# Spreading the mLSTM decay and bound rows over 128 partitions: from selector products and copies to a DRAM scratch read back by the ACT queue

## The chip, the cores and the metric

The kernel runs on one core of one Trainium2 chip. The metric is device time in microseconds (us) of one execution, from one launch that does the whole step; smaller is better. The profile is one further execution, recorded by the hardware profiler.

## The reference, cut to what matters

The reference is one inference step of a two-layer decoder trunk. Each layer has two token mixers, an mLSTM (matrix memory) with four heads of width 128 and a sparse attention, merged by gates and followed by a SwiGLU channel mixer. There are 512 prompt tokens and 8 sequences of 4 new tokens, 544 columns in all. The change lies in the mLSTM heads:

```python
F = jnp.cumsum(fc, axis=-1)
a = ic - F
mt = F + jnp.maximum(m[..., None], lax.cummax(a, axis=a.ndim - 1))
logD = jnp.where(tril, a[..., None, :] + (F - mt)[..., :, None], -jnp.inf)
S = jnp.einsum('bhtd,bhsd->bhts', qc, kc) * jnp.exp(logD)
inter = jnp.exp(m[..., None] + F - mt)
num = jnp.einsum('bhts,bhse->bhte', S, vc) + inter[..., None] * jnp.einsum('bhtd,bhde->bhte', qc, C)
den = jnp.sum(S, axis=-1) + inter * jnp.einsum('bhtd,bhd->bht', qc, n)
h = num / jnp.maximum(jnp.abs(den), jnp.exp(-mt))[..., None]
```

Per head, three rows over the tokens are wanted on all 128 partitions: the decay `F - mt` (544 values), the bound `exp(-mt)` of the denominator (544), and `inter` (32, the new tokens alone). They are computed on 4 partitions, one per head.

## The kernel before, in words

The work is one long program per layer, with semaphores between five engines (PE, ACT, DVE, POOL, SP). SP streams 512 KB weight units through a ring of four; ACT and DVE split each into a high and a low part, and PE multiplies both. This goes on through the whole kernel, in `product3`, `sweep` and `fill`.

In a layer, the input products come first, then convolution, then the gate rows: DVE computes the rows on 4 partitions (`rows_ready`), ACT takes four exponentials of them (lines 1440 to 1443, `wexp_ready`). Beside them PE makes the eight q and k products of the heads (`mq`, `mk`, line 947), which ACT evicts in order (line 1447); a PSUM bank pair comes free only with ACT's copy, and there are four pairs. PE then turns two gate rows into columns (`aw`, line 957) and makes the token-major keys (`kw`, line 967), which DVE scales and evicts (line 1799).

Then come the heads, NK = 20 steps per layer, five per head: four blocks of 128 prompt tokens (j = 0 to 3) and one step for the new tokens (j = 4). In a step, PE makes the scores (`scores`, line 990), ACT makes the decay matrix E by exponentials (lines 1509 and 1510) of the spread row `gbc` and of its masked block `gmask`, which DVE adds up in `masked` (line 1814), DVE multiplies scores and E into St (line 1861), and PE multiplies St by the values and by ones (`numden`, lines 1004 and 1005). To give PE work in between, each step but the last of a head carries a `fill`: 24 matmuls of a weight product for later (lines 1050 to 1052). All of this order is written by hand, engine by engine.

The rows are spread in `spread`, twice per head. On PE (lines 971 to 982) a selector `sel4` of 4 by 128 times a row gives 128 equal rows in PSUM banks 6 and 7, first for the decay, then for the bound and `inter`. On ACT (lines 1453 to 1462) three copies bring them to SBUF as `gbc`, `inter` and `enm`. The second product waits until the first is copied. For head 0, PE does the first before `fill(0)` and the second behind it, and it waits before the first one until all four bank pairs are drained (`drained`, line 1057), that is for DVE's last `kw` eviction. For the other heads both lie around the fill of the step j = 2 of the head before. The state update `new_state` uses the same banks 6 and 7, and DVE's addition in `new_states` frees them (`head_fin`, line 1827).

```python
            for a in range(2):
                mm = pe.matmul(ps[:, 6 + a, 0:NHALF], sel4[0:MH, h, :], r[:, a * NHALF:(a + 1) * NHALF],
                               start=True, stop=True)
```

Of the kernel before, what the change touches and what calls it, by code (L numbers as in the profile page):

```python
# [9 lines left out]
ALU = mybir.AluOpType  # L10
# [83 lines left out]
def columns(spec):  # L94
    at, out = 0, {}
    for name, width in spec:
# [16 lines left out]
CORE, CORE_W = columns([("gbc", 2 * N), ("enm", 3 * N), ("int", 2 * NS), ("E", 2 * 512), ("St", 2 * 512),  # L113
# [33 lines left out]
             "rows_ready": 1, "kws_copied": 1, "wexp_ready": 1, "bc_done": 8, "bc_ready": 8, "ms_done": 20, "gm_ready": 20, "e_ready": 20,  # L147
# [7 lines left out]
def build_step(nc, xT_in, W_in, small_in, const_in, c0_in, pages_in, table_in, win_in, cwin_in,  # L155
               y_out, fm_out, raw_out, knew_out, tm_out, u_out, pC_out, pn_out, m_out, sC_out, oldwin_out, x_kept):
    with ExitStack() as ctx:
# [123 lines left out]
        gbc = cut(CORE, "gbc", "p (a n) -> p a n", a=2)  # L281
        enm = cut(CORE, "enm", "p (a n) -> p a n", a=3)
        inter = cut(CORE, "int", "p (a n) -> p a n", a=2)
# [114 lines left out]
        bc_done = sem("bc_done")  # L398
        bc_ready = sem("bc_ready")
# [277 lines left out]
        def gpsimd_layer(pool, layer):  # L677
# [50 lines left out]
            for h in range(MH):  # L728
                if h == 2:
                    pool.wait_ge(fill_free, since(layer, fill_free, FILL["pc", 0] + 1))  # L730
                    pool.dma_start(pC_out[layer], pCs.rearrange("p h e -> p (h e)")).then_inc(mix_stored, 16)
                pool.wait_ge(bc_ready, since(layer, bc_ready, 2 * h + 2))
                pool.wait_ge(c0_landed[h % 2], since(layer, c0_landed[h % 2], 16 * (h // 2 + 1)))
                pool.wait_ge(nd_done, since(layer, nd_done, (h + 1) * (TT + 1)))
                C = Cst[:, h % 2]
                dec = per_seq(inter[:, h % 2, :])[:, :, DECT - 1:DECT]
                pool.tensor_tensor(C, C, bc(dec, [P, DECB, MD]), ALU.mult).then_inc(c_decayed, 1)
                if h + 1 < MH:
                    values_by_seq(h + 1)
                pool.wait_ge(head_fin, since(layer, head_fin, h + 1))  # L740
                pool.dma_start(sC_out[layer, h],
                               Cst[:, h % 2, :, :].rearrange("p b e -> p (b e)")).then_inc(cstored, 16)
                if h + 2 < MH:
                    pool.wait_ge(cstored, since(layer, cstored, 16 * (h + 1)))
                    load_c0(h + 2)
# [64 lines left out]
        def tensor_layer(pe, layer):  # L810
# [160 lines left out]
            def spread(h, which):  # L971
                x = 2 * h + which
                if x >= 1:
                    pe.wait_ge(bc_ready, since(layer, bc_ready, x))
                r = row(G_) if which == 0 else row(EN_)
                for a in range(2):
                    mm = pe.matmul(ps[:, 6 + a, 0:NHALF], sel4[0:MH, h, :], r[:, a * NHALF:(a + 1) * NHALF],
                                   start=True, stop=True)
                if which == 1:
                    mm = pe.matmul(ps[:, 6, NHALF:NHALF + NS], sel4[0:MH, h, :], introw, start=True, stop=True)  # L980
                mm.then_inc(bc_done, 1)

# [35 lines left out]
            def new_state(h):  # L1018

                pe.wait_ge(vb_ready, since(layer, vb_ready, h + 1))  # L1020
                pe.wait_ge(bc_ready, since(layer, bc_ready, min(2 * h + 4, 2 * MH)))
# [322 lines left out]
        def scalar_layer(act, layer):  # L1344
# [98 lines left out]
            act.activation(introw, introw, ACT.Exp).then_inc(wexp_ready, 1)  # L1443
            for h in range(MH):
# [5 lines left out]
            act.wait_ge(u_stored, since(layer, u_stored, 16))  # L1450
            read_out(layer, act, ("aw", 0))

            def spread(h):
                if h >= 2:
                    act.wait_ge(head_fin, since(layer, head_fin, h - 1))
                if h >= 3:
                    act.wait_ge(num_ready, since(layer, num_ready, h - 2))
                act.wait_ge(bc_done, since(layer, bc_done, 2 * h + 1))
# [33 lines left out]
            spread(0)  # L1492
            for k in range(NK):
# [7 lines left out]
                if j == 3 and h + 1 < MH:  # L1501
# [4 lines left out]
                if j < TT:  # L1506
                    if j < TT - 1:
                        act.wait_ge(bc_ready, since(layer, bc_ready, 2 * h + 1))
# [167 lines left out]
        def vector_layer(dve, layer):  # L1676
# [117 lines left out]
            ins.then_inc(pair_free[q % 4], 1)  # L1794
            for i in range(TT):
                done(("kw", i))
# [8 lines left out]

            dve.wait_ge(const_landed, 16)

            def masked(k):
                h, j = divmod(k, TT + 1)
                dve.wait_ge(bc_ready, since(layer, bc_ready, 2 * h + 1))  # L1810
                if k >= 2:
                    dve.wait_ge(e_ready, since(layer, e_ready, k - 1))
                if j < TT:
                    dve.tensor_tensor(gmask[:, k % 2, :], gbc[:, h % 2, j * P:(j + 1) * P], con("sneg"), ALU.add).then_inc(gm_ready, 1)
                else:
                    dve.tensor_tensor(gmask[0:NS, k % 2, 0:NS], gbc[0:NS, h % 2, SEQ:N], con("m32")[0:NS, :], ALU.add).then_inc(gm_ready, 1)
# [25 lines left out]
            masked(0)  # L1842
            masked(1)
            for k in range(MH * (TT + 1)):
                h, j = divmod(k, TT + 1)
                if j == 0:
# [3 lines left out]
                    dve.wait_ge(bc_ready, since(layer, bc_ready, 2 * h + 2))  # L1850
# [30 lines left out]
                if j == TT:  # L1881

                    dve.wait_ge(nd_done, since(layer, nd_done, (h + 1) * (TT + 1)))
                    parts = ((ps[:, 3, :], enm[:, h % 3, 0:SEQ]), (ps[:, 4, NS:2 * NS], enm[:, h % 3, SEQ:N]))
# [502 lines left out]
```

## Time and profile before

| | |
|---|---|
| median of 3 runs | 1994.31 us (1988.74 to 1999.93) |
| the profiled execution, its own time | 1996.8 us |
| its span, first to last instruction | 1995.1 us |
| mean granted TensorE clock | 0.978 of full speed |
| PE busy | 1934.7 us (97%) |
| DVE busy | 997.6 us (50%) |
| ACT busy | 678.8 us (34%) |
| POOL busy | 107.3 us (5%) |
| bytes moved by DMA | 180.88 MB, mean 91 GB/s |

A timeline row gives the start, the duration from first to last instruction of the row, engine, line, operation, tiles and count; in brackets the engine's idle time before it and the instruction that ended that. An fp32 matmul shows as two matmul instructions, and neighbouring ones overlap, so the distance between two starts tells what PE spends, not the duration. The heads of the two layers lie at about 101 to 226 us and 1085 to 1213 us of the span.

### The profile page before, as it was taken

The numbers are of one execution on the slowest core, as the hardware profiler recorded it, in microseconds if no ns is written. First come the engines' busy times: TensorE is split into PE (matmuls) and PEld (weight loads), VectorE is DVE, ScalarE is ACT, GpSimd is POOL, SyncE is SP. The second block draws the span as 40 slices with busy tenths as digits, with TensorE's granted clock in tenths as the row PEclk, the third lists the DMA queues.
The fourth block names the chain that finished last, engine by engine and source line by source line (L and its number), as shares of the span: only waits on it lengthen the run. The fifth ranks groups of instructions, "written<-read, shape, count | busy, mean of one in ns | idle before, by whom it ended". The sixth has DMA issues, their size and how long they took to land. (4 is left out here: it accounts for less than half of the span.)

```text
span 1995.1 us, 34659 instructions
## 1 busy us (share of the span) xinstructions
PE 1934.7 (97%) x14490; PEld 1774.2 (89%) x14490; DVE 997.6 (50%) x1728; ACT 678.8 (34%) x1325; POOL 107.3 (5%) x167
## 2 busy tenths in 40 slices
PE   8999999999999999999999999999999999999996
PEld 7778887669999999999987888876799999999996
DVE  7434556754455442444474256567444654334434
ACT  3523326663233221222235223367522422212221
POOL 0011211000000000000001012200000000000000
PEclk9998989999999999999999999999999999999998
DMA  6202344003322223222241123620133222222221
GB/s 231 63 33 69 109 149 167 22 23 99 116 86 85 86 94 99 85 94 87 64 164 43 43 80 98 208 99 22 47 109 102 85 90 91 85 86 95 86 85 45
DMA packets 48956, 180.88 MB, mean 91 GB/s; under 512 B 6714, under 2 KB 6746, under 8 KB 48226
## 3 DMA queue, kind: packets, MB, share of 16 engines
q1 hardware_dynamic: 40178, 142.71, 21.3%
q0 software_dynamic: 8624, 35.96, 5.6%
q8 instruction: 116, 1.90, 0.4%
q14 instruction: 38, 0.31, 0.0%
HBM read 165.83 MB, written 16.94 MB: 92 GB/s over the span
## 5 line engine op out<-in xcount | busy, mean ns | idle before, releaser
L862 PE MATMUL ps<-xh,late_w 128*128 128x272 f32 x3328 | 557.4, 288 | 1.8 <-ACT slab L1571 1.8
L1704 DVE TENSOR_TENSOR late_w<-ring,late_w 128x1024 fp32r<-128x1024 f32 x180 | 220.7, 1226 | 556.8 <-ACT late_w L1375 556.8
L862 PEld LDWEIGHTS ps<-xh,late_w 128*128 128x128 f32 x3328 | 469.9, 188 | 2.3 <-issue 2.1
L1375 ACT CAST late_w<-ring 128x1024 fp32r<-128x1024 f32 x180 | 188.5, 1047 | 632.5 <-PE ps L862 632.5
L862 PE MATMUL ps<-xl,late_w 128*128 128x272 f32 x1664 | 343.1, 288 | 0.0
L862 PEld LDWEIGHTS ps<-xl,late_w 128*128 128x128 f32 x1664 | 261.5, 189 | 0.0
L862 PE MATMUL ps<-ah,late_w 128*128 128x272 f32 x1408 | 234.7, 288 | 0.0
L862 PEld LDWEIGHTS ps<-ah,late_w 128*128 128x128 f32 x1408 | 198.8, 188 | 0.0
L862 PE MATMUL ps<-mh,late_w 128*128 128x272 f32 x576 | 98.9, 289 | 0.0
L1050 PE MATMUL ps<-xh,fill_w 128*128 128x272 f32 x256 | 85.0, 332 | 0.8
L1544 ACT ACTIVATE slab<-ps,stat 128x31 f32<-128x31 f32 (+5 forms) x204 | 84.1, 445 | 4.7 <-PE ps L1147 4.5
L1554 ACT ACTIVATE slab<-slab,stat 128x128 f32<-128x128 f32 (+4 forms) x140 | 69.1, 550 | 46.7 <-DVE stat L2004 46.4
L1292 PE MATMUL ps<-xh,fill_w 128*128 128x272 f32 x256 | 83.1, 325 | 0.0
L862 PEld LDWEIGHTS ps<-mh,late_w 128*128 128x128 f32 x576 | 82.3, 188 | 0.1
L862 PE MATMUL ps<-al_first,late_w 128*128 128x272 f32 x384 | 79.3, 288 | 0.0
L1051 PE MATMUL ps<-xl,fill_w 128*128 128x272 f32 x256 | 78.7, 308 | 0.0
L1052 PE MATMUL ps<-xh,fill_w 128*128 128x272 f32 x256 | 78.6, 307 | 0.0
L1294 PE MATMUL ps<-xh,fill_w 128*128 128x272 f32 x256 | 76.1, 297 | 0.0
L1293 PE MATMUL ps<-xl,fill_w 128*128 128x272 f32 x256 | 76.0, 297 | 0.0
L1292 PEld LDWEIGHTS ps<-xh,fill_w 128*128 128x128 f32 x256 | 50.8, 198 | 26.5 <-issue 25.6
L888 PE MATMUL ps<-xT,ring 128*128 128x272 f32 x256 | 62.0, 404 | 8.8 <-DVE ring L1674 8.8
L888 PEld LDWEIGHTS ps<-xT,ring 128*128 128x128 f32 x256 | 50.2, 197 | 19.5 <-DVE ring L1674 8.8
(343 smaller groups left out, 3275.2 us busy)
## 6 DMA issues: line engine op xcount, KB each, us to landing
ring<-in_W SPq DMA_DIRECT2D x258, 512.0 KB, 3.5
slab<-in_pages POOLq DMA_DIRECT2D x64, 128.0 KB, 2.5
slab<-in_c POOLq DMA_DIRECT2D x8, 512.0 KB, 5.4
out_sC<-slab POOLq DMA_DIRECT2D x8, 512.0 KB, 3.0
slab<-in_win POOLq DMA_DIRECT2D x2, 2048.0 KB, 9.1
out_oldwin<-in_cwin POOLq DMA_DIRECT2D x2, 2016.0 KB, 14.3
xT<-in_xT SPq DMA_DIRECT2D x8, 272.0 KB, 6.0
xT<-in_xT POOLq DMA_DIRECT2D x8, 272.0 KB, 3.5
```

The source lines that it names most:

```text
L862: mm = pe.matmul(out[:, a, :], w[:, k * P:(k + 1) * P], x[:, a * NHALF:(a + 1) * NHALF], start=start, stop=stop)
L888: mm = pe.matmul(out[:, a, :], w[:, k, :], xT[:, k, a * NHALF:(a + 1) * NHALF], start=(k == 0), stop=(k == KC - 1))
L1050: pe.matmul(ps[:, 5, 0:NHALF], wh[:, w], xh[:, c, cols], start=(c == 0), stop=False)
L1051: pe.matmul(ps[:, 5, 0:NHALF], wh[:, w], xl[:, c, cols], start=False, stop=False)
L1052: mm = pe.matmul(ps[:, 5, 0:NHALF], wl[:, w], xh[:, c, cols], start=False, stop=(c == KC - 1))
L1292: pe.matmul(ps[:, 0, 0:NHALF], wh[:, w], xh[:, k, cols], start=(k == 0), stop=False)
L1293: pe.matmul(ps[:, 0, 0:NHALF], wh[:, w], xl[:, k, cols], start=False, stop=False)
L1294: mm = pe.matmul(ps[:, 0, 0:NHALF], wl[:, w], xh[:, k, cols], start=False, stop=(k == KC - 1))
L1375: act.copy(hi, ring[:, u % RING, 0:hi.shape[1]]).then_inc(wh_ready, 1)
L1544: ins = act.activation(part(prob(k), k, r), part(score(k), k, r), ACT.Exp, bias=stat[:, k % 3, r:r + 1], accum_out=stat[:, 3 + k % 3, r:r ...
L1554: ins = act.activation(part(prob(k), k, r), part(prob(k), k, r), ACT.Copy, scale=stat[:, 8 + k % 3, r:r + 1])
L1704: dve.tensor_tensor(lo, ring[:, u % RING, 0:hi.shape[1]], hi.bitcast(F32), ALU.subtract).then_inc(wl_ready, 1)
```

## The change

The three rows are stored to a DRAM tensor, `spread_kept`, as soon as ACT's exponentials are done, by three DMAs that ACT issues (4 partitions each). When they have landed, ACT issues per head two DMAs that read one head's row back with a partition step of zero, 128 partitions of 576 values (`gbc` and `inter` in one tile now) and of 544 (`enm`). For head 0 this stands in ACT's order behind the evictions of the first `mq` and `mk`; for the other heads at j = 2 of the head before, where for heads 2 and 3 ACT waits for `head_fin`. PE's selector products and ACT's copies are gone. `fill(0)` now comes right after `scores(0)`; the wait for the drained banks moves behind it and `scores(1)`. DVE does `masked(0)` and `masked(1)` ahead of the last of its four `kw` evictions. `new_state` of heads 1 to 3 waits for the `head_fin` before it.

```diff
+            act.wait_ge(wexp_ready, since(layer, wexp_ready, 1))
+            act.dma_start(spread_kept[layer, :, 0:N], row(G_)).then_inc(rows_kept, 16)
+            act.dma_start(spread_kept[layer, :, N:N + NS], introw).then_inc(rows_kept, 16)
+            act.dma_start(spread_kept[layer, :, N + NS:SPREAD_W], row(EN_)).then_inc(rows_kept, 16)
+            def spread(h):
+
+                if h >= 2:
+                    act.wait_ge(head_fin, since(layer, head_fin, h - 1))
+                act.dma_start(gbc_int[:, h % 2, :], bc(spread_kept[layer, h:h + 1, 0:N + NS], [P, N + NS])).then_inc(g_landed, 16)
+                if h >= 1:
+                    act.wait_ge(en_landed, since(layer, en_landed, 16 * h))
+                if h >= 3:
+                    act.wait_ge(num_ready, since(layer, num_ready, h - 2))
+                act.dma_start(enm[:, h % 3, :], bc(spread_kept[layer, h:h + 1, N + NS:SPREAD_W], [P, N])).then_inc(en_landed, 16)
+
             for h in range(MH):
                 for name, dst, scale in (("mq", qm, 1.0), ("mk", km, MD ** -0.5)):
                     out, free = done((name, h))
                     act.activation(halves(dst[:, h, :]), out, ACT.Copy, scale=scale).then_inc(free, 1)
+                if h == 0:
+                    act.wait_ge(u_stored, since(layer, u_stored, 16))
+                    act.wait_ge(rows_kept, since(layer, rows_kept, 48))
+                    spread(0)
...
-            def spread(h):
...
-                act.copy(halves(gbc[:, h % 2, :]), ps[:, 6:8, 0:NHALF]).then_inc(bc_ready, 1)
-                act.wait_ge(bc_done, since(layer, bc_done, 2 * h + 2))
-                act.copy(inter[:, h % 2, :], ps[:, 6, NHALF:NHALF + NS])
-                act.copy(halves(enm[:, h % 3, :]), ps[:, 6:8, 0:NHALF]).then_inc(bc_ready, 1)
...
-                if j == 3 and h + 1 < MH:
+                if j == 2 and h + 1 < MH:
                     spread(h + 1)
...
             read_out(layer, pe, ("kw", 0))
             scores(0)
-            drained(group(layer, ("k", 2)))
-            spread(0, 0)
+            read_out(layer, pe, ("mk", MH - 1))
             fill(0)
-            spread(0, 1)
             for k in range(NK):
                 h, j = divmod(k, TT + 1)
                 if k + 1 < NK:
                     scores(k + 1)
-                last = j == 2 and h + 1 < MH
-                if last:
-                    if h >= 1:
-                        pe.wait_ge(head_fin, since(layer, head_fin, h))
-                    spread(h + 1, 0)
                 if k and k in FILL_AT:
                     fill(k)
-                if last:
-                    spread(h + 1, 1)
+                if k == 0:
+                    drained(group(layer, ("k", 2)))
...
+            dve.wait_ge(const_landed, 16)
             for i in range(TT):
+                if i == TT - 1:
+                    masked(0)
+                    masked(1)
                 done(("kw", i))
...
-            masked(0)
-            masked(1)
...
+    spread_kept = nc.dram_tensor("spread_kept", (DEPTH, MH, SPREAD_W), F32, kind="Internal").ap()
```

In PE's order, from the last `kw` product (line 967) to the products of the first step. Before (line 977 is the selector product, 980 that of `inter`, 1050 to 1052 the fill):

```order
L967 MATMUL ps<-small,slab 128x128 x3
L990 MATMUL ps<-slab 128x512 [waits pair_free0]
L977 MATMUL ps<-acc,const 128x272 [waits pair_free2,pair_free3,pair_free1,pair_free0]
L977 MATMUL ps<-acc,const 128x272
L1050 MATMUL ps<-xh,fill_w 128x272 [waits wl_ready]
...
L977 MATMUL ps<-slab,const 128x272 [waits bc_ready]
L977 MATMUL ps<-slab,const 128x272
L980 MATMUL ps<-slab,const 128x32
L990 MATMUL ps<-slab 128x384
L1004 MATMUL ps<-slab 128x512 [waits st_ready]
```

And in the change (981 is now the scores, 1042 to 1044 the fill, 995 the values product):

```order
L970 MATMUL ps<-small,slab 128x128 x3
L981 MATMUL ps<-slab 128x512 [waits pair_free0]
L1042 MATMUL ps<-xh,fill_w 128x272 [waits wl_ready,pair_free2]
...
L1044 MATMUL ps<-xh,fill_w 128x272
L981 MATMUL ps<-slab 128x384
L995 MATMUL ps<-slab 128x512 [waits pair_free3,pair_free2,st_ready,pair_free1,pair_free0]
```

The five selector matmuls are gone, and the wait for the drained banks stands behind the fill and the second scores. The same five are missing once per head, 40 matmuls in all.

In ACT's order, from the last exponential of the rows on. Before (line 1447 evicts the q and k products, 1459 to 1462 copy the spread rows):

```order
L1443 ACTIVATE slab<-slab 4x32
L1447 ACTIVATE slab<-ps 128x544 [waits pair_done] x8
L1459 COPY slab<-ps 128x544 [waits pair_free3,bc_done,u_stored,pair_done]
L1461 COPY slab<-ps 128x32 [waits bc_done]
L1462 COPY slab<-ps 128x544
```

And in the change (1428 is that exponential, 1447 still the evictions):

```order
L1428 ACTIVATE slab<-slab 4x32
L1430 DMA spread_kept<-acc 4x544 [waits wexp_ready]
L1431 DMA spread_kept<-slab 4x32
L1432 DMA spread_kept<-slab 4x544
L1447 ACTIVATE slab<-ps 128x544 [waits pair_done] x2
L1437 DMA slab<-spread_kept 128x576 [waits rows_kept,u_stored]
L1442 DMA slab<-spread_kept 128x544
L1447 ACTIVATE slab<-ps 128x544 [waits pair_done] x6
```

Three DMA issues now stand ahead of the eight evictions, and a wait for the three stores with two more issues stands behind the second of them.

## Rows read from the trace of the kernel before

**Rows 1.** The page, part 1: busy time, share of the span, instructions.
```profile
PE 1934.7 (97%) x14490; PEld 1774.2 (89%) x14490; DVE 997.6 (50%) x1728; ACT 678.8 (34%) x1325; POOL 107.3 (5%) x167
```

**Rows 2.** Waits of PE, 84 to 226 us: waiter, releaser, total us, times, longest.
```profile
PE ps L1004 <- DVE slab L1861: 1.5, 1, 1.5
PE ps L977 <- DVE slab L1799: 1.1, 1, 1.1
```

**Rows 3.** Timeline of PE, layer 0, `scores(0)` to the first values product.
```profile
101.26 1.02 PE L990 MATMUL ps<-slab 128*128 128x512 f32 x2
103.38 1.15 PE L977 MATMUL ps<-acc,const 4*128 4x272 f32 x4 [1.09 <-DVE slab L1799]
104.46 0.39 PE L1050 MATMUL ps<-xh,fill_w 128*128 128x272 f32 x1
...
107.69 1.18 PE L977 MATMUL ps<-slab,const 4*128 4x272 f32 x4
...
108.94 0.91 PE L990 MATMUL ps<-slab 128*128 128x384 f32 x2
111.32 1.12 PE L1004 MATMUL ps<-slab 128*128 128x512 f32 x2 [1.47 <-DVE slab L1861]
```

**Rows 4.** Timeline of PE, layer 0, the two products for head 1.
```profile
118.17 1.18 PE L977 MATMUL ps<-acc,const 4*128 4x272 f32 x4
119.28 0.39 PE L1050 MATMUL ps<-xh,fill_w 128*128 128x272 f32 x1
...
122.51 1.18 PE L977 MATMUL ps<-slab,const 4*128 4x272 f32 x4
...
123.76 0.48 PE L1004 MATMUL ps<-slab 128*128 128x256 f32 x1
```

**Rows 5.** Timeline of ACT and PE, layer 0, the q and k products.
```profile
91.18 0.21 ACT L1443 ACTIVATE slab<-slab 4x32 f32<-4x32 f32 x1
91.41 3.44 ACT L1447 ACTIVATE slab<-ps 128x544 f32<-128x544 f32 x6
...
92.09 3.93 PE L947 MATMUL ps<-slab,small 128*128 128x272 f32 x16 [1.06 <-ACT slab L1447]
...
95.96 0.71 PE L957 MATMUL ps<-const,sq 4*128 4x4 f32 x10
```

**Rows 6.** One DMA issue of SP by its line: duration ns min/median/max, first and last start.
```profile
L670 SPq DMA_DIRECT2D table<-in_table x1: 348/348/348, 9.5 to 9.5; - x1
```

**Rows 7.** DMA issues by line: count, KB each, median us from issue to landing.
```profile
xT<-in_xT POOLq DMA_DIRECT2D x8, 272.0 KB, 3.5
...
out_u<-slab POOLq DMA_DIRECT2D x2, 118.0 KB, 7.8
...
out_pn<-nstat POOLq DMA_DIRECT2D x2, 18.0 KB, 2.5
out_m<-rstd POOLq DMA_DIRECT2D x2, 8.5 KB, 1.8
```

**Rows 8.** Timeline of DVE, layer 0, `kw` evictions and `masked`.
```profile
99.03 4.20 DVE L1799 TENSOR_SCALAR slab<-ps,awt 128x128 f32<-128x128 f32 x16
105.39 1.59 DVE L1814 TENSOR_TENSOR slab<-slab,const 128x128 f32<-128x128 f32 x2 [2.16 <-ACT slab L1459]
...
110.58 0.69 DVE L1861 TENSOR_TENSOR slab<-ps,slab 128x512 f32<-128x512 f32 x1 [0.38 <-ACT slab L1510]
```

**Rows 9.** Timeline of DVE and PE, layer 0, state addition and a values product behind it.
```profile
143.98 1.21 DVE L1827 TENSOR_TENSOR slab<-slab,ps 128x1024 f32<-128x1024 f32 x1
...
156.02 0.70 PE L1004 MATMUL ps<-slab 128*128 128x256 f32 x2
```

**Rows 10.** Stretches: PE, PEld, DVE, ACT, POOL busy; PEclk (granted clock), DMA share, GB/s.
```profile
84.00:112.00 28.00, 24.38 (x137) 19.19 (x136) 10.48 (x34) 13.42 (x28) 5.97 (x6) 1.00 0.00 1
164.00:172.00 8.00, 8.00 (x35) 7.12 (x36) 4.87 (x12) 2.06 (x5) 1.91 (x1) 0.57 0.16 50
1088.00:1104.00 16.00, 14.53 (x58) 10.93 (x57) 4.03 (x10) 3.77 (x10) 4.90 (x5) 0.68 0.00 0
```

More of the change, by code:

```diff
@@ L280, in build_step @@
         pCs = cut(CORE, "pC", "p (h e) -> p h e", h=MH)
-        gbc = cut(CORE, "gbc", "p (a n) -> p a n", a=2)
+        gbc_int = cut(CORE, "gbc", "p (a n) -> p a n", a=2)
+        gbc = gbc_int[:, :, 0:N]
         enm = cut(CORE, "enm", "p (a n) -> p a n", a=3)
-        inter = cut(CORE, "int", "p (a n) -> p a n", a=2)
+        inter = gbc_int[:, :, N:N + NS]
         Et = cut(CORE, "E", "p (a n) -> p a n", a=2)
@@ L397, in build_step @@
         wexp_ready = sem("wexp_ready")
-        bc_done = sem("bc_done")
-        bc_ready = sem("bc_ready")
+        rows_kept = sem("rows_kept")
+        g_landed = sem("g_landed")
+        en_landed = sem("en_landed")
         ms_done = sem("ms_done")
@@ L731, in gpsimd_layer @@
                     pool.dma_start(pC_out[layer], pCs.rearrange("p h e -> p (h e)")).then_inc(mix_stored, 16)
-                pool.wait_ge(bc_ready, since(layer, bc_ready, 2 * h + 2))
+                pool.wait_ge(g_landed, since(layer, g_landed, 16 * (h + 1)))
                 pool.wait_ge(c0_landed[h % 2], since(layer, c0_landed[h % 2], 16 * (h // 2 + 1)))
@@ L969, in tensor_layer @@
                 mm.then_inc(pair_done, 1)
[L971 to L981, printed above, removed]
             def scores(k):
@@ L1020, in new_state @@
                 pe.wait_ge(vb_ready, since(layer, vb_ready, h + 1))
-                pe.wait_ge(bc_ready, since(layer, bc_ready, min(2 * h + 4, 2 * MH)))
+                if h >= 1:
+                    pe.wait_ge(head_fin, since(layer, head_fin, h))
                 pe.wait_ge(kws_copied, since(layer, kws_copied, 1))
@@ L1507, in scalar_layer @@
                     if j < TT - 1:
-                        act.wait_ge(bc_ready, since(layer, bc_ready, 2 * h + 1))
+                        act.wait_ge(g_landed, since(layer, g_landed, 16 * (h + 1)))
                         act.activation(Et[:, k % 2, P:SEQ - j * P], gbc[:, h % 2, (j + 1) * P:SEQ], ACT.Exp, bias=awt[:, j, 0, h:h + 1])
@@ L1794, in vector_layer, with masked @@
             ins.then_inc(pair_free[q % 4], 1)
+            def masked(k):
+                h, j = divmod(k, TT + 1)
+                dve.wait_ge(g_landed, since(layer, g_landed, 16 * (h + 1)))
+                if k >= 2:
+                    dve.wait_ge(e_ready, since(layer, e_ready, k - 1))
+                if j < TT:
+                    dve.tensor_tensor(gmask[:, k % 2, :], gbc[:, h % 2, j * P:(j + 1) * P], con("sneg"), ALU.add).then_inc(gm_ready, 1)
+                else:
+                    dve.tensor_tensor(gmask[0:NS, k % 2, 0:NS], gbc[0:NS, h % 2, SEQ:N], con("m32")[0:NS, :], ALU.add).then_inc(gm_ready, 1)
+            dve.wait_ge(const_landed, 16)
             for i in range(TT):
+                if i == TT - 1:
+                    masked(0)
+                    masked(1)
                 done(("kw", i))
@@ L1804, in vector_layer @@
                     read_out(layer, dve, (name, h))
[L1806 to L1816, printed above, removed]
             def new_states(h):
@@ L1849, in vector_layer @@
                         dve.wait_ge(nd_done, since(layer, nd_done, h * (TT + 1)))
-                    dve.wait_ge(bc_ready, since(layer, bc_ready, 2 * h + 2))
+                    dve.wait_ge(g_landed, since(layer, g_landed, 16 * (h + 1)))
                     link(dve.tensor_tensor(qi[:, 0, :], qm[:, h, SEQ:N], inter[:, h % 2, :], ALU.mult))
@@ L1883, in vector_layer @@
                     dve.wait_ge(nd_done, since(layer, nd_done, (h + 1) * (TT + 1)))
+                    dve.wait_ge(en_landed, since(layer, en_landed, 16 * (h + 1)))
                     parts = ((ps[:, 3, :], enm[:, h % 3, 0:SEQ]), (ps[:, 4, NS:2 * NS], enm[:, h % 3, SEQ:N]))
@@ L2354 @@
     x_kept = nc.dram_tensor("x_kept", (P, KC, N), F32, kind="Internal").ap()
+    spread_kept = nc.dram_tensor("spread_kept", (DEPTH, MH, SPREAD_W), F32, kind="Internal").ap()
     oap = {n: nc.dram_tensor("out_" + n, s, F32, kind="ExternalOutput").ap() for n, s in outs.items()}
-    build_step(nc, *args, *(oap[n] for n in ("y", "fm", "raw", "knew", "tm", "u", "pC", "pn", "m", "sC", "oldwin")), x_kept)
+    build_step(nc, *args, *(oap[n] for n in ("y", "fm", "raw", "knew", "tm", "u", "pC", "pn", "m", "sC", "oldwin")), x_kept, spread_kept)
     got = run_bass_kernel_spmd(nc, [ins], core_ids=[0]).results[0]
```

15 lines of the change are left out of this document (5 added, 10 removed).

## The prediction

> **What bounds the kernel now.** I read the page first: PE is busy for 97% of the span and the next engine, DVE, for half of it [rows 1]. So whatever is taken off PE's own sequence counts, unless another engine is then late. Next I asked for PE's waits in the stretch that the change touches, 84 to 226 us: there are three of over a microsecond, two at the start of the heads [rows 2] and one at the q and k products ahead of them [rows 5]. Layer 1 has the same three, with the same lengths. Everywhere else in the heads PE runs from one instruction into the next; there its path sets the end. Third, the timeline of PE shows what a selector product costs: not the duration of the row, since matmuls overlap, but the distance to the start of the work behind it [rows 3, 4].
>
> **The selector products.** For heads 1 to 3 the first pair runs from 118.17 us to the fill's start at 119.28 us, 1.11 us; the second, with `inter`, from 122.51 to 123.76 us, 1.25 us [rows 4]. Both lie on PE's path with no wait beside them: 2.36 us per head, 3 heads, 7.08 us per layer. For head 0 the same pieces are 104.46 - 103.38 = 1.08 us and 108.94 - 107.69 = 1.25 us [rows 3], 2.33 us per layer.
>
> **The waits of head 0.** PE waits 1.09 us for DVE's last `kw` eviction before the first selector product, and 1.47 us for St before the first values product [rows 2, 3]. The second wait is a chain: copy of the bound on ACT, exponentials, St at 110.58 us [rows 8]. In the change that chain starts from a landed DMA, early enough (below), and the drain is asked for only behind the fill. Both waits go: 2.56 us per layer.
>
> **What ACT's new issues cost.** This is the price on the other side. ACT's exponentials end at 91.39 us, and its first eviction follows at 91.41 us; PE waits 1.06 us for it [rows 5]. Now three DMA issues come first. No row shows an issue by ACT; the nearest is one by SP, 0.35 us [rows 6]. Its bounds are nothing (if ACT's compute runs beside them) and twice as much. I take 0.35 us: the issues end near 92.5 us, the first eviction at 93.2 us, the second at 93.7 us. Then ACT stands until the stores have landed. A store of the same 4x544 shape took 1.8 us, so landing near 94.3 us; two more issues to 95.0 us; the third eviction ends at 95.7 us. PE's last two products, which need that bank pair, start then and take two of the 0.97 us that the row of four gives (95.96 - 92.09 = 3.87 us), so the `aw` product comes at 97.66 instead of 95.96 us: 1.70 us later, per layer. All behind it on PE (`aw`, `kw`, `scores(0)`) is later by as much.
>
> The smallest store has runs of 128 bytes. In the trace, `out_u` with runs of 236 bytes (59 values) took 7.8 us for 118 KB, while 18 KB in runs of 144 bytes took 2.5 us [rows 7]: the cost goes by the number of runs. Four runs should cost next to nothing. I keep 1.8 us and hold 7.8 us as the upper bound; 1.8 us is what the nearest shape shows. The Trainium skill (DMA: Bandwidth & Descriptors, Specifications) says that below 512 bytes the engines read, modify and write; the `out_u` row agrees, and if that were a price per transfer, the layer would be 6.0 us later.
>
> **What must be there in time.** PE reaches the first values product at 102.96 (scores, shifted by 1.70) + 1.03 (scores: 103.38 - 1.09 - 101.26) + 3.23 (fill) + 0.91 (`scores(1)`) = 108.13 us, against 111.32 [rows 3]: 3.19 us earlier, which is 2.33 + 2.56 - 1.70. By then DVE must have St. The broadcast is issued at 94.3 us; 272 KB land in 3.5 us [rows 7], so near 98 us. DVE reaches `masked(0)` after three quarters of its `kw` work, 99.03 + 1.70 + 3.15 = 103.9 us, six microseconds later. Two `masked` (0.56 us), the last `kw` (1.05 us), two small products and St (0.69 us) end near 106.7 us, 1.4 us ahead of PE. The first `masked` took over a microsecond beside POOL's additions [rows 8]; one such slowdown still fits.
>
> **Edits at nothing.** The copies taken from ACT and 16 of the 22 issues given to it lie beside PE's fills. For heads 2 and 3 ACT now waits for `head_fin` one step earlier, ahead of the exponentials of that step. For head 2 that is the addition that ends at 143.98 + 1.21 = 145.19 us; with two issues and the exponentials, St is there near 147 us, and the values product that wants it stood at 156.02 us [rows 9], 2.4 us earlier in the change (153.7 us). The cover is 6 us of fills; if it were gone, each us of a later addition would cost PE one. The 16 broadcasts move 4.6 MB beside 181 MB; the DMA engines are idle up to the first broadcast and at 16% in a stretch between heads [rows 10].
>
> **The clock.** In layer 1 the stretch with the two waits of head 0 was granted 0.68 of the clock for 16 us, part of it at 1.2 GHz, which costs 5.1 us; the same place in layer 0 kept 1.00 [rows 10]. Before the fall PE had stood for the waits of rows 2. These waits go, but the one at the evictions grows from 1.06 to some 2.3 us, with 0.5 us more at the next pair. A fall after it would cost as 164 to 172 us does, 8 times 0.43 or 3.4 us, or half that. I take the 5.1 us of layer 1 as gained and one half fall of 1.7 us in each layer as lost: -1.7 us. Bounds: -5.1 and +6.8 us.
>
> **Sum.** Two layers of 7.08 + 3.19 = 10.27 us are 20.5 us, with the clock 22.2 us. The profiled execution took 1996.8 us, so 1974.6 us; the median of the runs stands 2.5 us below it, and against that I forecast **1972 us**.
>
> **The rivals.**
> - *Stores land late.* If they take `out_u`'s 7.8 us, ACT stands 6.0 us longer in front of the evictions, and PE with it: 1972 + 12 = 1984 us. For: a write to DRAM that must be confirmed, three of them on one new queue. Against: no other transfer is under way there [rows 10].
> - *The clock falls after the longer wait* fully in both layers, and layer 1 falls as it did: 1994.3 - 20.5 + 6.8 = 1981 us. For: layer 1 shows falls after shorter waits [rows 10]. Against: the wait of 1.06 us at the same place was followed by none. The Trainium skill (TensorE: Matmul & The Clock Gate, HAM oscillation) says that a stream broken by a wait on data in each round runs cold again each time; layer 1 agrees and layer 0 doesn't.
> - *The broadcast is slow*, and the kernel slower than before. All 16 DMA engines read one 2304-byte row eight times each, which the trace doesn't show. Head 0 tolerates about 11 us from issue to landing (94.3 us to DVE's turn and the 1.4 us in hand), heads 2 and 3 about 13 us (issue near 146 us; DVE would stand in front of the St that PE wants a fill and two values products, some 6 us, behind 153.7 us). At a landing of T us a layer loses T - 11 + 2(T - 13) and has 10.3 us in hand: the balance turns at T near 15.8 us. At 20 us it is 9 + 14 - 10.3 = 12.7 us lost per layer, 2020 us. Against: transfers of this size land in 3.5 us.
> - *The gain is not passed on.* The attention behind the heads could be bound by page loads on POOL. But these are released by the heads' own last scores, so they move along; if not, 1994 us.
> - *More than forecast.* ACT's issues cost nothing and no fall follows: 1994.3 - 20.5 - 3.4 - 5.1 = 1965 us.
>
> **How the numbers follow.** The forecast has 0.66 (1967 to 1979 us by what the clock does), late stores 0.12, the clock 0.10, more than forecast 0.06, no gain 0.03, the slow broadcast 0.03. The range, 1963 to 1985 us, takes in the first four and leaves out some 0.1, with the spread of the runs of before (11 us between lowest and highest). What a measurement can tell from no change is 0.5%, 10 us: 1984.3 us is that border. Below it lie the forecast, the clock, the better case and half of late stores: 0.88. Same: 0.09, the other half and no gain. Slower: 0.03.
>
> **What would show it.** Right: no selector matmul, PE's distance from `scores(0)` to the first values product near 5.2 us instead of 10.06, the waits of rows 3 gone, heads 1 to 3 shorter by 2.4 us each, the wait at the evictions (line 947 in the old numbering) of 2 to 3 us. Wrong: a wait of PE for St or for the drained banks that ends in a landing; evictions held up by more than 4 us; a PE path as much shorter, with the clock giving it back.

## The result, and the profile of the changed kernel

The changed kernel takes **1961.26 us** (median of 4 runs, 1959.23 to 1966.47) against 1994.17 us of the kernel before, measured beside it (4 runs, 1988.74 to 1999.93): a ratio of 0.9838, 95% interval 0.9819 to 0.9857. Measured again in a later group, it took 1964.35 us (5 runs) at a ratio of 0.9856 (0.9836 to 0.9877). It is faster, by 30 to 33 us. The forecast was 1972 us, a gain of 22 us, with a range from 1963 us up: the first time lies just below that range, the later one just inside it. The profiled execution has a span of 1960.3 us, a granted clock of 0.982 and a time of its own of 1962.01 us.

The page, part 1, after the change (compare [rows 1]):

```profile
PE 1903.5 (97%) x14410; PEld 1752.6 (89%) x14410; DVE 996.8 (51%) x1728; ACT 669.9 (34%) x1301; POOL 107.4 (5%) x167
```

PE has 80 matmul instructions fewer (40 matmuls), is busy 31.2 us less, and still fills 97% of the span. It remains the bound.

PE's waits from 84 to 226 us (waiter, releaser, total us, times, longest), as [rows 2] before:

```profile
PE ps L950 <- ACT slab L1447: 2.3, 1, 2.3
PE ps L1020 <- DVE slab L1882: 0.4, 1, 0.4
```

Both waits of [rows 2], for St and for the drained banks, are gone. The wait at the evictions (line 950 is 947 of before) has grown from the 1.06 us of [rows 5] to 2.3 us. The second row, 0.4 us, belongs to a state update, where PE waited 0.5 us before.

The timeline of PE at head 0 (scores, fill, scores of the next step, values product), as [rows 3]:

```profile
102.54 1.02 PE L981 MATMUL ps<-slab 128*128 128x512 f32 x2
103.00 0.69 PE L1042 MATMUL ps<-xh,fill_w 128*128 128x272 f32 x1
...
106.42 0.81 PE L981 MATMUL ps<-slab 128*128 128x384 f32 x2
107.07 1.02 PE L995 MATMUL ps<-slab 128*128 128x512 f32 x2
```

From `scores(0)` to the first values product PE now needs 4.53 us instead of 10.06, and it runs from one instruction into the next.

The same at the place of the two products for head 1, as [rows 4] (line 981 scores, 1042 and 1044 fill, 995 values, 996 ones; these rows are still head 0's work):

```profile
113.51 0.38 PE L981 MATMUL ps<-slab 128*128 128x128 f32 x2
113.65 0.37 PE L1042 MATMUL ps<-xh,fill_w 128*128 128x272 f32 x1
...
116.62 0.29 PE L1044 MATMUL ps<-xh,fill_w 128*128 128x272 f32 x1
116.75 0.59 PE L995 MATMUL ps<-slab 128*128 128x256 f32 x2
117.18 0.59 PE L996 MATMUL ps<-slab,ones 128*128 128x256 f32 x2
```

ACT and PE at the q and k products, as [rows 5] (ACTq are ACT's DMA issues; 1430 to 1432 the stores, 1437 and 1442 the broadcasts of head 0, 1447 the evictions, 960 `aw`):

```profile
91.03 0.21 ACT L1428 ACTIVATE slab<-slab 4x32 f32<-4x32 f32 x1
91.27 0.52 ACTq L1430 DMA_DIRECT2D spread_kept<-acc  x1
91.83 0.25 ACTq L1431 DMA_DIRECT2D spread_kept<-slab  x1
92.11 0.31 ACTq L1432 DMA_DIRECT2D spread_kept<-slab  x1
92.47 1.14 ACT L1447 ACTIVATE slab<-ps 128x544 f32<-128x544 f32 x2 [1.23 <-issue]
93.14 4.16 PE L950 MATMUL ps<-slab,small 128*128 128x272 f32 x16 [2.26 <-ACT slab L1447]
93.64 0.36 ACTq L1437 DMA_DIRECT2D slab<-spread_kept  x1
94.03 0.45 ACTq L1442 DMA_DIRECT2D slab<-spread_kept  x1
94.53 3.44 ACT L1447 ACTIVATE slab<-ps 128x544 f32<-128x544 f32 x6 [0.92 <-PE ps L950]
...
97.24 0.71 PE L960 MATMUL ps<-const,sq 4*128 4x4 f32 x10
```

The three issues put 1.23 us between the last exponential and the first eviction, near the forecast (1.1 us). The stores cost nothing beyond that: the second eviction ends at 92.47 + 1.14 = 93.61 us, and the broadcast, which waits for all three stores, issues at 93.64 us. So they had landed within 1.53 us of the last issue. This trace has no record of their landing itself; where POOL issues the same stores (experiment 3), they land in 1.6 to 1.8 us. The Trainium skill (DMA: Bandwidth & Descriptors, Anatomy of one DMA) gives a DMA issued by POOL a fixed cost of some 2 us, most of it the confirmed write to the target memory. The stores of experiment 3 stay a little below that figure, and the last one that ACT issues here is below it by 0.5 us or more.

DMA issues by line: count, KB each, median us from issue to landing.

```profile
slab<-spread_kept ACTq DMA_DIRECT2D x8, 288.0 KB, 3.6
...
slab<-spread_kept ACTq DMA_DIRECT2D x8, 272.0 KB, 4.9
```

A broadcast of one row to 128 partitions lands nearly like an ordinary transfer of that size ([rows 7] had 3.5 us for 272 KB): head 0's two take 3.4 and 3.7 us, and the longest of the sixteen, at head 3 of layer 0, 5.7 us. That head 0's are early is seen on DVE, as in [rows 8] (1792 `masked`, 1804 the last of the `kw` evictions, 1852 St):

```profile
103.41 0.47 DVE L1792 TENSOR_TENSOR slab<-slab,const 128x128 f32<-128x128 f32 x2
103.81 1.11 DVE L1804 TENSOR_SCALAR slab<-ps,awt 128x128 f32<-128x128 f32 x4
...
105.16 0.68 DVE L1852 TENSOR_TENSOR slab<-ps,slab 128x512 f32<-128x512 f32 x1
```

`masked` runs without a wait, and St is done at 105.84 us, 1.23 us before PE takes it at 107.07 us.

Stretches after the change (columns as in [rows 10]):

```profile
84.00:112.00 28.00, 25.74 (x153) 20.97 (x153) 10.34 (x36) 12.32 (x25) 6.01 (x6) 1.00 0.14 43
1068.00:1084.00 16.00, 16.00 (x101) 13.29 (x100) 7.42 (x23) 4.92 (x12) 5.49 (x5) 1.00 0.22 68
```

The second row holds head 0 of layer 1, which now starts some 17 us earlier. The clock there is full, where [rows 10] had 0.68 from 1088 to 1104 us.

**Where the time went.** I compared the starts of the same matmul in both traces. To take the clock out, I subtracted what the granted clock had lost in either trace up to that point (length of each half-clock stretch, times a half, also where PE stood).

| us, both layers | forecast | measured in the two profiles |
|---|---|---|
| head 0, from the first q product to its first values product | 6.4 | 4.1 + 3.7 = 7.8 |
| products of heads 1 to 3, from there to the third values product of head 2 | 14.2 | 8.6 + 8.7 = 17.3 |
| elsewhere, in steps of a few tenths | 0 | 1.2 |
| sum at equal clock | 20.5 | 26.3 |
| clock | 1.7 | 8.5 |
| span | 22.2 | 34.8 |

So the equal-clock gain is 5.8 us above the forecast, and the clock adds more than forecast. One profile of each kernel says little about the clock, though, and the experiments take that up.

### The profile page after: what moved, and what is told of

Read it like the earlier page. It is cut to its first block, busy times and chain, and to the rows that moved or that the text cites. A ratio compares the mean times of both kernels' runs of the same rounds, so it can differ in the third digit from the quotient of the medians.

```text
span 1960.3 us, 34501 instructions
## 1 busy us (share of the span) xinstructions
PE 1903.5 (97%) x14410; PEld 1752.6 (89%) x14410; DVE 996.8 (51%) x1728; ACT 669.9 (34%) x1301; POOL 107.4 (5%) x167
## 4 chain that ended last, share of the span: by engine, by line
PE 89%; DVE 5%; ACT 3%; DMA 1%; issue 1%; ACTq 0%; SPq 0%; DVEq 0%; POOLq 0%
PE ps L865 57%; PE ps L891 3%; PE ps L1132 2%; PE ps L1042 2%; PE ps L1113 2%; PE ps L1043 2%; PE ps L1044 2%; PE ps L1277 2%; PE ps L1150 2%; PE ps L1219 1%; PE ps L1278 1%; PE ps L1279 1%; PE ps L981 1%; PE ps L995 1%; PE ps L918 1%
```

## The experiments

The theory going in was that PE's path got shorter by the products and by the waits of head 0, less the price of ACT's issues, and that the products were worth more than I had read off. The rival was that the surplus is clock: products that use 4 of the array's 128 rows, or the waits, had kept it low, and removing them raised it.

**1. The products put back, unread.** PE computes the selector products again at nearly the old places, and nothing reads them; the rows still come from DRAM.

```diff
+            def again(h, which):
+                r = row(G_) if which == 0 else row(EN_)
+                for a in range(2):
+                    pe.matmul(ps[:, 6 + a, 0:NHALF], sel4[0:MH, h, :], r[:, a * NHALF:(a + 1) * NHALF],
+                              start=True, stop=True)
+                if which == 1:
+                    pe.matmul(ps[:, 6, NHALF:NHALF + NS], sel4[0:MH, h, :], introw, start=True, stop=True)
...
+                if last:
+                    if h >= 1:
+                        pe.wait_ge(head_fin, since(layer, head_fin, h))
+                    again(h + 1, 0)
                 if k and k in FILL_AT:
                     fill(k)
+                if last:
+                    again(h + 1, 1)
                 if k == 0:
                     drained(group(layer, ("k", 2)))
+                    again(0, 0)
+                    again(0, 1)
```

> The changed kernel with the selector products issued again on PE at (nearly) their old places, their results read by nobody; the DMA path stays. Net of the clock, the theory that a product costs the whole distance from the instruction ahead of it to the one behind it (2.75 us per head in the comparison of the two traces) expects 8 x 2.75 = 22 us more than the changed kernel; the step of the prediction (2.36 us per head) expects 18.9 us more. On the clock: if the falls of before came from the waits at the start of the heads, the granted clock stays near the changed kernel's 0.982 (some 36 us lost); if they came from products on 4 of 128 rows, it goes back to before's 0.978 (some 44 us lost). Time near 1982 us by the first and no change of clock, near 1991 us by products and clock together.

Measured: 1986.92 us (10 runs, 1984.91 to 1988.71), ratio to before 0.9968 (0.9953 to 0.9983). Most of the gain is gone. In the trace, at equal clock, this kernel ends 22.7 us behind the changed one: 2.26 and 2.25 us of it come at head 0 of the two layers, 8.2 and 8.4 us at heads 1 to 3, and the rest outside the heads. Its timeline of PE at head 0 (977 and 980 the products, 1003 the values):

```profile
107.02 0.81 PE L989 MATMUL ps<-slab 128*128 128x384 f32 x2
107.76 1.18 PE L977 MATMUL ps<-acc,const 4*128 4x272 f32 x4
108.78 1.08 PE L977 MATMUL ps<-slab,const 4*128 4x272 f32 x4
109.70 0.30 PE L980 MATMUL ps<-slab,const 4*128 4x32 f32 x2
109.93 1.13 PE L1003 MATMUL ps<-slab 128*128 128x512 f32 x2
```

From the scores to the values product it takes 109.93 - 107.02 = 2.91 us, where the changed kernel needs 107.07 - 106.42 = 0.65 us. At head 0, where the two products stand side by side, they cost 2.26 us; at heads 1 to 3, where each stands alone beside a fill, 16.6 us over six heads, 2.77 us per head, not the 2.36 that I took. Of the two sums expected, 22 and 18.9 us, the first is borne out. The granted clock of this kernel was 0.981 to 0.982 in all ten runs. It did not go back to the 0.977 to 0.980 that half of the runs of before have, so the products alone are not what held the clock down there.

**2. The drain asked for first again.** The order at head 0 is put back on PE and DVE, without the products.

```diff
-            read_out(layer, pe, ("mk", MH - 1))
+            drained(group(layer, ("k", 2)))
             fill(0)
...
-                if k == 0:
-                    drained(group(layer, ("k", 2)))
...
             for i in range(TT):
-                if i == TT - 1:
-                    masked(0)
-                    masked(1)
                 done(("kw", i))
...
+            masked(0)
+            masked(1)
```

> The changed kernel with its reordering at head 0 undone: PE waits for the drained banks ahead of the first fill again, and DVE does the two masked blocks behind all of its key evictions. PE should stand some 1.4 us there per layer, 2.8 us in all, net of the clock. If that wait is what made the clock fall in layer 1 of before, the lost clock grows by 1.7 to 5 us (mean clock 0.981 to 0.980); if the falls come from elsewhere, the clock stays at 0.982 and the time is near 1964 us.

Measured: 1968.85 us (4 runs, 1965.46 to 1969.79), ratio 0.9871 (0.9841 to 0.9901). The timeline of PE at head 0 shows the wait that came back:

```profile
103.17 1.02 PE L981 MATMUL ps<-slab 128*128 128x512 f32 x2
105.39 0.37 PE L1042 MATMUL ps<-xh,fill_w 128*128 128x272 f32 x1 [1.20 <-DVE slab L1799]
...
108.49 0.81 PE L981 MATMUL ps<-slab 128*128 128x384 f32 x2
109.13 1.02 PE L995 MATMUL ps<-slab 128*128 128x512 f32 x2
```

It stands in both layers. From the first q product to `fill(0)` this kernel needs 1.77 us more in layer 0 and 1.76 us in layer 1, the wait and some 0.6 us of switching around it. But the fill then takes 108.49 - 105.39 = 3.10 us instead of 3.42, and by the first values product 1.4 us is left in either layer, as expected. So 2.9 of the 7.8 us of head 0 come from the order alone. In all this trace ends 5.5 us later at equal clock; the other 2.6 us lie nearly all outside the heads, and I can't assign them. Two profiles of one kernel end 1.6 us apart (experiment 6). No fall of the clock followed that wait in layer 1, though before a fall stood behind it: the wait does not by itself bring the fall.

**3. The stores issued by POOL**, and the broadcast of head 0 by ACT only behind the sixth eviction.

```diff
+            pool.dma_start(spread_kept[layer, :, 0:N], row(G_)).then_inc(rows_kept, 16)
...
+            pool.dma_start(spread_kept[layer, :, N:N + NS], introw).then_inc(rows_kept, 16)
+            pool.dma_start(spread_kept[layer, :, N + NS:SPREAD_W], row(EN_)).then_inc(rows_kept, 16)
...
-            act.dma_start(spread_kept[layer, :, 0:N], row(G_)).then_inc(rows_kept, 16)
-            act.dma_start(spread_kept[layer, :, N:N + NS], introw).then_inc(rows_kept, 16)
-            act.dma_start(spread_kept[layer, :, N + NS:SPREAD_W], row(EN_)).then_inc(rows_kept, 16)
...
-                if h == 0:
+                if h == 2:
```

> The three stores issued by POOL instead of ACT, and the broadcast of head 0 issued by ACT behind the evictions of head 2. The wait of PE at the first evictions should fall from 2.26 us back to before's 1.06 us and the second one of 0.39 us go: 1.6 us per layer, 3.2 us in all, near 1958 us. If the landing of the broadcast were near its limit, the later issue would show as a wait of DVE at the masked block and the gain would be less.

Measured: 1959.75 us (4 runs, 1954.82 to 1961.24), ratio 0.9824 (0.9792 to 0.9856). ACT's first eviction follows its last exponential at once, and PE's wait is again what it was in [rows 5]:

```profile
91.75 3.44 ACT L1446 ACTIVATE slab<-ps 128x544 f32<-128x544 f32 x6
...
92.42 3.93 PE L953 MATMUL ps<-slab,small 128*128 128x272 f32 x16 [1.06 <-ACT slab L1446]
```

The stores' own landing is on record here (DMA issues by line: count, KB each, median us from issue to landing); the smallest, with runs of 128 bytes, lands no later than the large ones:

```profile
spread_kept<-slab POOLq DMA_DIRECT2D x2, 0.5 KB, 1.6
spread_kept<-slab POOLq DMA_DIRECT2D x2, 8.5 KB, 1.8
```

The price of ACT's issues is read from the distance between the first q product and `aw` on PE: 8.76 and 8.75 us before the change (layers 0 and 1), 10.19 and 9.99 us in the changed kernel, and here 8.76 us in both. The first q product before (line 947) and in the changed kernel (950):

```profile
87.20 3.83 PE L947 MATMUL ps<-slab,small 128*128 128x272 f32 x16
```

```profile
87.05 3.83 PE L950 MATMUL ps<-slab,small 128*128 128x272 f32 x16
```

So the five issues cost 1.43 and 1.24 us, and moving them gives all of it back. Nearly all of it is the three stores': PE's wait shrinks by 1.2 us in layer 0 and 1.0 in layer 1, and the two broadcasts account for the 0.23 us by which the row behind it was longer (4.16 us against 3.93). Of the 2.7 us the medians show 1.5 to 4.6, by which of the two measurements of the changed kernel they are held against.

**4. DVE evicts the first four q and k products**, ACT the last four; the stores stay with ACT.

```diff
-            for h in range(MH):
+            for h in range(2, MH):
...
-                if h == 0:
+                if h == 2:
...
+            for h in range(2):
+                for name, dst, scale in (("mq", qm, 1.0), ("mk", km, MD ** -0.5)):
+                    out, free = done((name, h))
+                    dve.tensor_scalar(halves(dst[:, h, :]), out, scale, 1.0, ALU.mult, ALU.mult).then_inc(free, 1)
```

> DVE, idle there, evicts the first four of the eight q and k products; ACT the last four, with its stores ahead of them and the wait for the stores behind the first two. Both waits of PE at the evictions go: 2.65 us per layer, 5.3 us in all, near 1956 us. If the clock falls follow from waits of PE, the lost clock is no more than the changed kernel's 36 us.

Measured: 1957.94 us (4 runs, 1954.51 to 1961.99), ratio 0.9818 (0.9784 to 0.9851). PE has no wait at the evictions in either layer, and the distance from the first q product to `aw` is 7.43 and 7.42 us, 2.76 and 2.57 us shorter than in the changed kernel: the 5.3 us that I expected. But at equal clock it stood only 2.4 us ahead of the changed kernel behind 1246 us (0.9 us of the difference was missing before the first q product already). Among PE's waits there is one that the first profile of the changed kernel doesn't have:

```profile
PE ps L1219 <- DMA ring<-in_W: 1.4, 1, 1.4
```

A weight unit came 1.4 us late once, in the attention behind the heads. Such waits stand in other profiles too (0.6 us in that of before, 1.3 us in that of experiment 3), so nothing ties this one to the edit. It accounts for part of what was given back in this trace; over its four executions the gain was kept (the table under experiment 6).

**5. Both easings together**, with the broadcast behind the last eviction.

```diff
+            pool.dma_start(spread_kept[layer, :, 0:N], row(G_)).then_inc(rows_kept, 16)
...
-            for h in range(MH):
+            for h in range(2, MH):
...
-                if h == 0:
+                if h == MH - 1:
...
+            for h in range(2):
+                for name, dst, scale in (("mq", qm, 1.0), ("mk", km, MD ** -0.5)):
+                    out, free = done((name, h))
+                    dve.tensor_scalar(halves(dst[:, h, :]), out, scale, 1.0, ALU.mult, ALU.mult).then_inc(free, 1)
```

> Both easings of the head-0 issues together: POOL issues the three stores, VectorE evicts the first four q/k products, and ScalarE issues all broadcasts behind the evictions. Theory (the ScalarE issues sit in the eviction wait and nowhere else): TensorE waits 0 to 0.3 us at the evictions as with VectorE's evictions alone, since that wait can't be removed twice; the result lies within 2 us of that kernel's 1957.9 us, so 1956 to 1960 us. Rival (the ScalarE issues also cost something further on, which POOL takes over): the two gains add, 1.5 and 3.3 us below 1961.3, so 1956.5 us or lower, with the start of the aw row products in either layer earlier than with VectorE's evictions alone by 0.9 us.

Measured: 1957.24 us (5 runs, 1950.81 to 1960.52), ratio 0.9817 (0.9795 to 0.9839). PE has no wait at the evictions, and the distance from the first q product to `aw` is 7.43 and 7.42 us, the same as in experiment 4 to the hundredth:

```profile
87.37 7.49 PE L953 MATMUL ps<-slab,small 128*128 128x272 f32 x32
...
94.80 0.71 PE L963 MATMUL ps<-const,sq 4*128 4x4 f32 x10
```

The gains don't add: the issues on ACT cost by holding up the evictions and by nothing else. This is the fastest median of the study, below both kernels, but experiment 4 can't be told from it. Against the changed kernel measured in the same group, both with 5 runs, it is 7 us faster, with intervals that just overlap (0.9795 to 0.9839, and 0.9836 to 0.9877).

**6. The changed kernel again**, for its clock over more executions.

> The changed kernel once more, for its mean granted clocks over more executions. Theory (part of the gain is clock): the executions show 0.981 to 0.984 and cluster above the 0.977 to 0.982 of the kernel before, some 34 us of lost time on average against some 39; the time is 1959 to 1967 us. Rival (the clock is chance, alike in both kernels): the mean clocks spread over 0.977 to 0.982 as well, lost time averages 39 us, and the time is 1962 to 1970 us.

Measured: 1964.35 us (5 runs, 1959.47 to 1967.13), clocks 0.981, 0.981, 0.981, 0.984, 0.984. Time lost to the clock is the span times one minus the mean granted clock (given to three digits, so to 1 us in one run):

| | executions | mean clocks | lost, mean us | span less lost, mean us |
|---|---|---|---|---|
| before | 22 | 0.977 to 0.982 | 39.4 | 1952.6 |
| changed | 9 | 0.981 to 0.984 | 34.4 | 1926.7 |
| changed, products again (1) | 10 | 0.981 to 0.982 | 36.7 | 1948.5 |
| changed, drain first (2) | 4 | 0.981 to 0.983 | 35.9 | 1930.7 |
| changed, POOL stores (3) | 4 | 0.982 to 0.985 | 33.3 | 1923.9 |
| changed, DVE evicts (4) | 4 | 0.980 to 0.984 | 34.7 | 1921.7 |
| changed, both (5) | 5 | 0.981 to 0.986 | 33.6 | 1921.0 |

At equal clock the change gains 25.9 us, as the two traces said (26.3), and the clock gives 5.0 us on average. The theory holds on average: four of the nine executions of the changed kernel, at 0.984, lie above all of those of before, and the other five, at 0.981 and 0.982, lie where half of those of before lie. The profiled execution of before, at 0.978, was one of its slower-clocked ones, and the 8.5 us of the traces overstate the clock. At equal clock the easings come out as their stage said: 2.8 us for experiment 3 (2.7 at the evictions), 5.0 and 5.7 us for 4 and 5 (5.3), and the products 21.8 us for experiment 1. Experiment 2 costs 4.0 us, against 2.9 at head 0.

This kernel's second profile, held against the same one of before, gives 24.7 us at equal clock instead of 26.3: 8.0 at head 0, 16.8 at the products of heads 1 to 3, and the rest nearly nothing. So a part of 1 or 2 us outside the heads says nothing in a single pair of traces. This profile also shows what I had feared of the longer wait. Its waits of PE, and the stretch behind the wait in layer 1 (columns as in [rows 10]):

```profile
PE ps L950 <- ACT slab L1447: 2.1, 1, 2.1
```

```profile
1058.00:1064.00 6.00, 6.00 (x26) 4.50 (x26) 0.00 (x0) 3.60 (x7) 0.00 (x0) 0.72 0.25 96
```

The granted mean of 0.72 over 6 us is 3.4 us at the lower level of 1.2 GHz, which costs 1.7 us. The first profile of the same kernel had 2.1 us of wait at the same place and no fall behind it. So the fall after the eviction wait comes in some executions and not in others. The Trainium skill (TensorE: Matmul & The Clock Gate, What's actually happening) says that the monitor runs free of the kernel's start, so that one kernel behaves differently from run to run. The two profiles agree, and so does the spread of the clocks of before, 36 to 46 us lost.

## Why the prediction was right in its direction and wrong in its size

**The bound, right.** PE's path set the end, and what was taken off it came through to the end: at equal clock 13.3 us were gained by the end of layer 0, and 26.2 us at the end of layer 1. The rival that the gain isn't passed on is out.

**The selector products, the step that failed.** The prediction priced them as "2.36 us per head, 3 heads, 7.08 us per layer", from the start of a product to the start of the work behind it. That leaves out the gap ahead of the product, and that the work behind it runs slower at first. The rows of before on PE around [rows 4], which the prediction didn't use, are the instructions ahead of each product, and the product with the ones that follows the values product:

```profile
117.86 0.39 PE L990 MATMUL ps<-slab 128*128 128x128 f32 x2
...
122.30 0.28 PE L1052 MATMUL ps<-xh,fill_w 128*128 128x272 f32 x1
...
124.30 0.59 PE L1005 MATMUL ps<-slab,ones 128*128 128x256 f32 x2
```

From the scores at 117.86 to the fill at 119.28 us [rows 4] are 1.42 us, and without the product 113.65 - 113.51 = 0.14 us: 1.28 us gone, not 1.11. From the last fill instruction at 122.30 to the values at 123.76 us are 1.46 us, and without 116.75 - 116.62 = 0.13 us: 1.33 us, not 1.25. These two gaps are 0.25 us per head, half of what was missing. From the values product to the one with the ones are then 124.30 - 123.76 = 0.54 us, and 117.18 - 116.75 = 0.43 us without the selector product ahead: 0.11 us more. From the first values product of head 0 to its third, with both products for head 1 between them, the change gains 2.76 us (123.76 - 116.75 less 111.32 - 107.07), and at equal clock 2.9 us on average for a head. Experiment 1, which put 2.77 us per head back, with the same 1.28, 1.34 and 0.10 us at these three places, says that nearly all of this belongs to the products. What it doesn't bring back is a gap of 0.2 us between the scores of the new tokens and the fill behind them, in four places, whose cause is open. Over six heads the term was 3.1 us too small.

**Head 0, right in its mechanism and 1.4 us too small.** Both waits went, as forecast. PE arrived at the first values product at 107.07 instead of 108.13 us. Of these 1.06 us, 0.15 us is this trace's earlier first q product (87.05 against 87.20 us). Another 0.27 us is ACT's price, 1.43 instead of 1.70 us, because the stores had landed 0.7 us before I expected. The other 0.64 us are gaps beside the products again: scores to fill 0.46 us (103.00 - 102.54), where I took 1.03 from a row that ended in the switch to the selector; `scores(1)` 0.65 instead of 0.91; and the fill, the other way, 3.42 where I had 3.23. St was ready 1.2 us ahead of PE (forecast 1.4). Over both layers the parts add up: products 4.5 us (experiment 1), the order 2.9 (experiment 2) and the wait for St 2.9 by its length, less 2.7 for ACT's issues (experiment 3), are 7.6 of the 7.8 us. Only the wait for St has no experiment of its own.

**The clock, right in sign, wrong in size.** I had 1.7 us: the 5.1 us of layer 1 gained and 3.4 lost behind the longer wait. Over the executions it is 5.0 us, so this term was 3.3 us too small, as much as the products. The falls behind head 0's waits in layer 1 are gone in both profiles of the changed kernel, and of eight longer waits at the evictions (two layers in the two profiles of the changed kernel and in those of experiments 1 and 2) one was followed by a half fall, where I had charged one for each. But the account isn't that simple: experiment 2 had a wait there again without a fall, in experiment 1 the clock lies between the two kernels (36.7 us lost), and with the longer wait eased or gone (experiments 3 to 5) 33.3 to 34.7 us are lost, hardly less than the 34.4 with it. What exactly sets the number of falls in the heads stays open; no run here separates it from chance execution by execution.

**Edits at nothing, right.** For head 2, ACT's wait for the state addition, its two issues and the exponentials stand like this (1820 the addition, 1437 the issue, 1852 St, 995 the values product; timelines of DVE, ACT and PE):

```profile
138.21 1.21 DVE L1820 TENSOR_TENSOR slab<-slab,ps 128x1024 f32<-128x1024 f32 x1
...
139.45 0.33 ACTq L1437 DMA_DIRECT2D slab<-spread_kept  x1
...
141.11 0.42 DVE L1852 TENSOR_TENSOR slab<-ps,slab 128x256 f32<-128x256 f32 x1 [1.69 <-ACT slab L1501]
...
147.60 0.59 PE L995 MATMUL ps<-slab 128*128 128x256 f32 x2
```

The issue follows the addition's end at 139.42 us at once, St is ready at 141.53 us, and PE wants it 6.1 us later: the cover that the prediction gave. Of the 22 new issues 12 lie beside PE's fills, not 16; the other ten are head 0's in the two layers, and the prediction priced them there.

**The rivals.** *Stores land late*: no, 1.53 us at most after the last issue, and in experiment 3 the store with runs of 128 bytes lands in 1.6 us, so no price per transfer for the runs under 512 bytes shows. *The slow broadcast*: no, medians of 3.6 and 4.9 us and 5.7 us at most, far below the 15.8 us at which it would decide. *The clock falls fully after the longer wait, and layer 1 falls as before*: no, one half fall in two profiles. *More than forecast*, 1965 us, came nearest to the time by another road: it wanted ACT's issues to cost nothing, and they cost 1.3 us a layer (experiment 3).

**The range.** Its lower end came from the clock and from ACT's price alone. The largest term, the products, stood in the sum as a single value without bounds, and 3 us were missing there; with them the low end had been below the measured time. That the later measurement falls inside the range is no merit of the sum: at equal clock it gains 5.4 us more than the 20.5 us forecast.

## What to carry to other kernels

Price an instruction that is to go from the start of the instruction ahead of it to the start of the one behind it, less the distance that these two will have as neighbours, since part of its cost lies in the gap ahead and part in a slower start of what follows. On a path without slack, a few DMA issues in front of an eviction cost the matmuls their full time (1.23 us for three here); put them on an engine that is idle there, or let an idle engine evict. And split a gain into a part at equal clock and the clock's own part, from several executions, before explaining its size from one pair of profiles.

## What the runs showed of the hardware that was not expected

- An issue by ACT's queue is not the same each time: 0.52, 0.25 and 0.31 us for the three stores, 0.36 and 0.45 us for the broadcasts of head 0 in layer 0. The first store's took 0.27 us in layer 1, and one broadcast's 1.58 us (head 1 of layer 1). POOL's issue of the same stores took 0.50 to 0.53 us in the trace of experiment 3.
- A confirmed store of 4 rows of 544 values to DRAM had landed 1.53 us after the issue or earlier, and in 1.6 to 1.8 us where POOL issues it. A row read back 128 times lands in 3.1 to 5.7 us, against 3.5 us for an ordinary transfer of 272 KB; whether the repeated reads of one place cost any of that isn't shown.
- A wait of 2.1 us was followed by a fall of the clock in one execution and by none in another of the same kernel, and one of 1.2 us (experiment 2) by none where 1.1 us had one before.
